# Hybrid decoder layer on 8 cores: scores ahead of decays at a head change, a split tanh, a phase boundary without a GpSimd drain, and a reordered prologue

### What is the reference?

```python
def layer(x, pos, s_gla, s_ret, mem_k, mem_v, ...):
    m, s_gla_new, s_ret_new = mixer_block(rmsnorm(x, g_pre_mix), ...)
    x = x + rmsnorm(m, g_post_mix)
    x = x + rmsnorm(cross_attn(rmsnorm(x, g_pre_xa), mem_k, mem_v, w_xq, w_xo), g_post_xa)
    hf = rmsnorm(x, g_pre_ffn)
    x = x + rmsnorm(jnp.square(jax.nn.relu(hf @ w_up)) @ w_down, g_post_ffn)

def mixer_block(h, ...):
    z = h @ w_in          # gq gk gv gr ga_low rq rk rv rg gate_a gate_b
    log_alpha = log_sigmoid(ga_low @ w_gla_a2 + b_gla_a) / 16
    o_g, s_gla_new = chunked_decay_linear_attn(gq * 128 ** -0.5, gk, gv, log_alpha, s_gla)
    o_g = rmsnorm(o_g, g_gla_head) * silu(gr)
    o_r, s_ret_new = chunked_decay_linear_attn(rotary(rq), rotary(rk) * 128 ** -0.5, rv, log_gamma, s_ret)
    o_r = groupnorm(o_r, g_ret_head) * silu(rg)
    merged = sigmoid(gate_a) * o_g + sigmoid(gate_b) * o_r
    return merged @ w_mix_out, s_gla_new, s_ret_new
```

### Which lines change?

- At the first gated unit of heads 1 to 3, ScalarE copies the retention queries and keys first and does the decays and exponentials after that; VectorE does the mask of the retention scores ahead of the new unit's first products.
- The tanh of 512 columns becomes two of 256; the second writes over its own half of the PSUM bank, where VectorE reads it. The bank is free after the second gate product instead of the first.
- Behind the tail, GpSimd no longer drains, and TensorE waits for none of the others; the others wait for a shorter list.
- In the prologue the copies and the low-rank matmuls come about two tiles later in the lists of ScalarE and TensorE, so that the sums of squares go ahead; w_ga is laid out in 128 rows on the host side and has a semaphore of its own; the first head weights are issued at tile 7 instead of 9.

```diff
-    def others(self, engine, e, n):
-        for o in self.of:
+    def others(self, engine, e, n, names=None):
+        for o in names or self.of:
...
         if t == "rA":
-            return d_u(c[1], c[2])
+            return d_w(c[1], c[2])
...
     def pe_mixer(pe):
         pe.wait_ge(*ld_cb("all"))
...
-                if t == min(4 * j + 3, 16):
-                    for i in range(max(0, t - 3), t + 1):
+                if t == min(4 * j + 6, 16):
+                    for i in range(4 * j, min(4 * j + 4, 17)):
                         pe.wait_ge(*hT_done(i))
+                    pe.wait_ge(*ld_ga("all"))
                     pe_chunk(pe, ("gal", j))
...
     def act_mixer(act):
...
-            if n and (n - 1) % 2:
-                hT_copy(act, n - 1)
-            for j in range(5):
-                if n == min(4 * j + 3, 16) and j:
-                    gal(act, j - 1)
+            if n > 3 and n % 2 == 0 and n < 18:
+                hT_copy(act, n - 3)
+            if n == 17:
+                hT_copy(act, 15)
+            if n in (8, 12, 16):
+                gal(act, n // 4 - 2)
+        gal(act, 3)
         gal(act, 4)
+        hT_copy(act, 17)
...
-                act.activation(out=m.T[j % 2][:], in_=b, func=AF.Tanh, scale=0.5).then_inc(*a_T.up(*c[1:]))
+                act.activation(out=m.T[j % 2][:, 0:256], in_=b[:, 0:256], func=AF.Tanh, scale=0.5).then_inc(*a_T.up(*c[1:], 0))
+                act.activation(out=b[:, 256:512], in_=b[:, 256:512], func=AF.Tanh, scale=0.5).then_inc(*a_T.up(*c[1:], 1))
...
             if w[1] == "R":
                 qkT()
+                if u is not None and u[1:] == ("G", 0) and u[0]:
+                    decays(act, u[0])
+                    expcum(act, u)
...
-            if u[1:] == ("R", 3) and u[0] < 3:
-                decays(act, u[0] + 1)
-                expcum(act, (u[0] + 1, "G", 0))
...
-            dve.wait_ge(*a_T(u, i))
+            dve.wait_ge(*a_T(u, i, 1))
...
-            dve.scalar_tensor_tensor(out=dst, in0=m.T[j % 2][:, 256:512], scalar=1.0, in1=dst, op0=ALU.add, op1=ALU.mult).then_inc(*d_w.up(u, i))
+            dve.scalar_tensor_tensor(out=dst, in0=b[:, 256:512], scalar=1.0, in1=dst, op0=ALU.add, op1=ALU.mult).then_inc(*d_w.up(u, i))
...
+        if u is not None and u[1:] == ("G", 0) and u[0]:
+            while pre:
+                pre.pop(0)()
         for c in qs:
             chunk_q(c)
...
-        pool.dma_start(out=m.wga[:], in_=w_ga.ap().rearrange("(k p) n -> p k n", p=128)).then_inc(*ld_cb.dma("all"))
+        pool.dma_start(out=m.wga[:], in_=w_ga.ap().rearrange("p (k n) -> p k n", k=8)).then_inc(*ld_ga.dma("all"))
...
-            if n == 9:
+            if n == 7:
                 load_w(pool, 1)
...
     def sync(sp):
...
-        phase.end(sp, "sp", 2)
+        phase.done(sp, "sp", 2)
+        phase.others(sp, "sp", 2, ("pe", "act", "dve"))
+        sp.wait_ge(*g_2("x", "f", *xo_order(3)[-1]))
         sp_ffn(sp)
...
     def gpsimd(pool):
...
-        phase.end(pool, "pool", 2)
+        phase.others(pool, "pool", 2, ("pe", "act", "dve", "sp"))
         pool_ffn(pool)
...
     def tensor(pe):
...
-        phase.end(pe, "pe", 2)
+        phase.done(pe, "pe", 2)
         pe_ffn(pe)
...
     def scalar(act):
...
-        phase.end(act, "act", 2)
+        phase.done(act, "act", 2)
+        phase.others(act, "act", 2, ("pe", "dve"))
         act_ffn(act)
...
     def vector(dve):
...
-        phase.end(dve, "dve", 2)
+        phase.done(dve, "dve", 2)
+        phase.others(dve, "dve", 2, ("pe", "act"))
         dve_ffn(dve)
```

More of the change, by code:

```diff
@@ L152, in emit @@
     memp = din("memp", [256, D])
-    w_in = din("w_inh", [8, D, D]); w_ga = din("w_ga", [D, 16])
+    w_in = din("w_inh", [8, D, D]); w_ga = din("w_ga", [128, 128])
     w_a2 = din("w_a2", [16, 512]); b_a = din("b_a", [1, 512])
@@ L338, in emit @@
     phase = Phases(sig)
-    ld_c = sig("ld_const"); ld_gp = sig("ld_premixrow"); ld_cb = sig("ld_constbf"); ld_x = [sig("ld_x%d" % i) for i in range(5)]
+    ld_c = sig("ld_const"); ld_gp = sig("ld_premixrow"); ld_cb = sig("ld_constbf"); ld_ga = sig("ld_gatelow"); ld_x = [sig("ld_x%d" % i) for i in range(5)]
     ld_w = [sig("ld_wslot%d" % i) for i in range(3)]; ld_gain = {a: sig("ld_gain" + a) for a in "GR"}
@@ L628, in pe_mixer @@
         pe.wait_ge(*ld_cb("all"))
-        order = list(range(17)) + [17, 18]
-        for n, t in enumerate(order):
+        for n in range(19):
+            t = n
             pe.wait_ge(*d_xn(t))
@@ L2331 @@
     shared = {
-        "w_inh": w_inh, "w_ga": np.ascontiguousarray(wi[:, O_GA:O_GA + 16]), "w_a2": f(w_gla_a2)[0], "b_a": f(b_gla_a)[0].reshape(1, 512),
+        "w_inh": w_inh, "w_ga": np.ascontiguousarray(wi[:, O_GA:O_GA + 16].reshape(8, 128, 16).transpose(1, 0, 2)).reshape(128, 128), "w_a2": f(w_gla_a2)[0], "b_a": f(b_gla_a)[0].reshape(1, 512),
         "g_gh": f(g_gla_head)[0].reshape(1, D), "g_rh": f(g_ret_head)[0].reshape(1, D),
```

### What did one profiled run look like?

How to read it: one execution, slowest core, us unless ns; L and a number is a source line. 1 busy time by engine, 2 the same in 40 slices (tenths; PEclk the granted TensorE clock), 3 DMA queues, 4 the chain that set the end, 5 groups by cost and what they waited for, 6 DMA issues and landing times.

```text
span 1794.0 us, 28711 instructions; the slowest of 8 cores (1779.8 to 1794.0 us)
## 1 busy us (share of the span) xinstructions
PE 1468.6 (82%) x8816; PEld 805.5 (45%) x8940; DVE 812.9 (45%) x1605; ACT 621.9 (35%) x1220; POOL 483.2 (27%) x685
## 2 busy tenths in 40 slices
PE   3579897889777978988686778777669999999997
PEld 1345454445444544545444444343224444545453
DVE  4366666656666567665443443534321130313040
ACT  3434252344333344433343454433411130313030
POOL 3232223223323243223532424351410201110102
PEclk9699998999899999999898989887889999999999
DMA  8753323222602342348573707274999201111100
GB/s 206 161 109 100 102 47 73 77 66 64 109 24 89 96 68 57 118 102 158 169 133 59 177 13 163 85 133 91 165 165 169 83 12 65 48 53 36 65 25 35
DMA packets 105771, 169.13 MB, mean 94 GB/s; under 512 B 7636, under 2 KB 59860, under 8 KB 105624
## 3 DMA queue, kind: packets, MB, share of 16 engines
q0 software_dynamic: 36496, 61.94, 22.2%
q1 hardware_dynamic: 69128, 105.36, 18.6%
HBM read 182.54 MB, written 46.66 MB: 128 GB/s over the span
## 4 chain that ended last, share of the span: by engine, by line
PE 59%; DVE 11%; issue 10%; DMA 7%; ACT 6%; POOL 4%; POOLq 2%; DVEq 1%; ACTq 0%; SPq 0%; another core or an unknown queue 0%
PE ps L485 17%; PE ps L2093 12%; PE ps L2187 12%; PE ps L1461 4%; PE ps L490 2%; DMA xscr<-t 2%; PE ps L2175 2%; POOLq L78 1%; DVE t L911 1%; PE ps L1491 1%; PE ps L1446 1%; DMA t<-mscr 1%; DMA t<-cmv 1%; PE ps L1530 1%; DVE t L951 1%
## 5 line engine op out<-in xcount | busy, mean ns | idle before, releaser
L485 PE MATMUL ps<-t 128*128 128x256 bf16 (+1 forms) x2664 | 453.3, 322 | 4.2 <-issue 1.8
L485 PEld LDWEIGHTS ps<-t 128*128 128x128 bf16 x2720 | 266.3, 100 | 155.7 <-issue 29.6
L2093 PE MATMUL ps<-t 128*128 128x384 bf16 (+1 forms) x1280 | 239.3, 350 | 17.6 <-POOLq L78 17.0
L1166 POOL TENSOR_SCALAR t<-t 128x1 f32<-128x1 f32 (+1 forms) x140 | 32.4, 232 | 670.2 <-ACT t L2203 383.4
L2187 PE MATMUL ps<-t 128*128 128x512 bf16 x939 | 207.9, 381 | 4.5 <-DVE t L2218 3.4
L2093 PEld LDWEIGHTS ps<-t 128*128 128x128 bf16 x1280 | 125.4, 98 | 129.5 <-issue 21.9
L2113 DVE SCALAR_TENSOR_TENSOR t<-ps,t 128x384 bf16<-128x384 f32 (+1 forms) x160 | 97.3, 610 | 150.9 <-ACT t L2105 150.9
L1220 POOL TENSOR_TENSOR t<-t 128x512 f32<-128x512 f32 x64 | 82.5, 1289 | 305.2 <-DVE t L965 304.5
L812 ACT ACTIVATE t<-ps 128x512 f32<-128x512 f32 x136 | 80.5, 592 | 205.9 <-PE ps L485 204.6
L2187 PEld LDWEIGHTS ps<-t 128*128 128x128 bf16 x960 | 94.3, 98 | 117.8 <-issue 6.2
L2105 ACT ACTIVATE t<-ps 128x384 bf16<-128x384 f32 (+1 forms) x160 | 85.1, 532 | 165.5 <-PE ps L2093 158.8
(11 more groups left out here) (163 smaller groups left out, 1980.3 us busy)
## 6 DMA issues: line engine op xcount, KB each, us to landing
t<-xp SPq DMA_DIRECT2D x32, 512.0 KB, 6.2
t<-w_inh POOLq DMA_DIRECT2D x8, 2048.0 KB, 18.2
xscr<-t SPq DMA_DIRECT2D x17, 512.0 KB, 5.1
t<-xscr SPq DMA_DIRECT2D x17, 512.0 KB, 3.7
t<-sgla SPq DMA_DIRECT2D x16, 512.0 KB, 7.2
oglas<-t SPq DMA_DIRECT2D x16, 512.0 KB, 3.2
t<-sret SPq DMA_DIRECT2D x16, 512.0 KB, 6.9
orets<-t SPq DMA_DIRECT2D x16, 512.0 KB, 3.4
```

The source lines that it names most:

```text
L485: mm = pe.matmul(out=bank(b)[:, off:off + w], lhsT=m.hT[:, k, c0 + i * 128:c0 + (i + 1) * 128], rhs=sl[:, k, w0:w0 + w], start=(k == 0), s ...
L2093: mm = pe.matmul(out=bank(up_bank(b, r))[:, 0:128 * T].rearrange("p (i t) -> p i t", i=T), lhsT=w[:, k, (f % 4) * 128:(f % 4) * 128 + 128] ...
```

### How long did it take before?

| what | value |
|---|---|
| time, median of 3 | 1794.56 us (1792.59 to 1801.54) |
| profiled execution | 1795.56 us; span 1794.0 us on its slowest core |
| spans of the 8 cores | 1779.8 to 1794.0 us; granted TensorE clock 0.927 to 0.930 |
| busy share | PE 82%, DVE 45%, ACT 35%, POOL 27% |
| chain that ended last | PE 59%, DVE 11%, issue 10%, DMA 7%, ACT 6%, POOL 4%, POOLq 2% |
| prologue | first normalised tile written at 10.6 us; last sum of squares begins at 74.3 us; first head's gate matmuls begin at 80.3 us |
| waits of PE for the copy of retention queries and keys (L547 <- L779), 140 to 960 us | 38.6 us in 12, longest 8.5 us |
| gate products on DVE, 140 to 960 us | L963 (one operand in PSUM) 127 of 414 ns; L965 (operands in SBUF) 127 of 579 ns |
| ScalarE activation of 256 columns out of PSUM, 140 to 960 us | L767, 60 of 380 ns |
| down projection of the first block | PE waits for t<-w_dn three times between 1360 and 1390 us; its last group of matmuls ends at 1391.8 us |

### What happened to the run time?

The kernel now needs 1.4% less time.

The changed kernel takes 1772.41 us (median; the kernel before beside it 1796.72 us), a ratio of 0.9864 with a 95% interval of 0.984 to 0.9887, so about 24 us faster. The profiled execution took 1770.16 us, with core spans of 1753.5 to 1768.6 us.

What follows compares the result with a forecast made beforehand. TensorE was taken to be held by ScalarE's order at changes of head, GpSimd's drain at the feed-forward, and w_ga and ScalarE's wait in the prologue. 18 + 8 + 8 - 2 = 32 us gave 1763 us, range 1748 to 1780.

Steps and rivals of the forecast that it cites:

- 18 at the changes of head: At three changes of head, TensorE's 8.36 us idle time gets filled with about 5 us of work; 6 us gained each.
- 8 at the feed-forward: Entry to the feed-forward: without GpSimd's drain (TensorE waits 17.01 us) w_down's stream ends some 8 us earlier.
- 8 in the prologue: Prologue: TensorE, held by w_ga until 19.25 us, and the sums come sooner; DMA caps the gain at 8 us.
- 2 for the split tanh: At 136 gates: ScalarE pays about 170 ns more, VectorE's second product about as much less; later bank release loses 2 us.
- The strongest way to no gain: At 136 gates, second tanh and later release delay state casts and chunk banks 0.25 us each: 34 us back, 1796 us.

### Why was the prediction right, and where its terms were off?

The forecast was 1763 us (1748 to 1780), 32 us faster, as the sum of 18 at the changes of head, 8 at the feed-forward, 8 in the prologue, less 2 for the split tanh. Measured were 1772.41 us against 1796.72, about 24 us faster. The direction and the three sources were right; the sum was too large by about 8 us, some 6 of them at the feed-forward and some 3.5 at the changes of head, less 1.5 that the split tanh did not cost.

**The main cause: the order of ScalarE's and VectorE's lists at the three changes of head.** Done alone, it took 14.5 us off the median span of the cores that kept a granted clock of 0.922 or more (1786.7 to 1772.2 us). The prediction said that the idle 8.36 us ahead of the retention scores would be filled with scores, one gate chunk, one value chunk and two updates, until the query product that frees the next bank. That is what the trace shows: the scores go on at once, the eight matmuls after them run at full clock (1.89 us instead of 3.62), and a stop of 3.44 us is left for the query product. From the last retention block of a head to the first gated block of the next it takes 20.2 to 20.4 us instead of 25.3 to 25.7. The term was 6 us for each change, and about 5 came by the next head's first gate product. With the two orders changed alone the three changes gain 16.3 us by the first gate product of the unit after that, and some 3.6 us of it are lost again elsewhere in the mixer (from its first gate product to its last 739.2 us instead of 751.9), 2.0 of them in a stretch whose granted clock changed with its place (last section). That loss the prediction did not have. One thing the prediction did not see: ScalarE's order alone gives only 8.9 of these 16.3 us, because with VectorE's old order the second update stops 5.21 us for the mask.

**The feed-forward: the term that was mis-sized.** The prediction took 8 us, the length of the time in which the DMA engines were nearly idle during GpSimd's drain, and had the stream of w_down end that much sooner. With the boundary changed alone, the stretch from the tail's last product to the end shrank by 2.5 us (510.4 to 507.9) and the core spans by 1.9. In the changed kernel the loads were indeed issued 11.7 us sooner (w_down's first 24.2 us after the tail's last product instead of 35.9, medians over the cores), but w_down's last piece landed only 3.5 us sooner (101.9 instead of 105.4). Two things lie between. The idle time, added up as the idle share of the 16 DMA engines from 15 to 50 us after the tail's last product, was 5.9 us on the median core and not 8; core 4, whose two slices had been read for all, had the most, 7.3 us. It did go (0.1 us in the changed kernel). But the stream now ends unevenly: in the last 10 us before the last piece of w_down lands, the engines stand idle for 4.1 us instead of 1.7 (medians over the cores), so that only some 3.5 of the 5.9 us are left. These are about those 10 us on core 4, first before, then after (the DMA share is the last number but one):

```profile
1378.00:1383.00 5.00, 3.61 (x16) 1.48 (x16) 0.00 (x0) 0.00 (x0) 0.00 (x0) 1.00 1.11 210
1383.00:1388.00 5.00, 3.56 (x15) 1.50 (x16) 0.00 (x0) 0.00 (x0) 0.00 (x0) 1.00 0.71 134
```

```profile
1345.00:1350.00 5.00, 4.08 (x14) 1.42 (x13) 0.00 (x0) 0.00 (x0) 0.00 (x0) 0.74 0.76 137
1350.00:1355.00 5.00, 3.60 (x17) 1.48 (x16) 0.00 (x0) 0.00 (x0) 0.00 (x0) 1.00 0.16 30
```

The kernel with the new boundary alone shows the same (0.0 us idle in the middle, 3.8 at the end); why the stream ends unevenly no run shows. Loads that were already in flight landed later: the last piece of w_up issued in the tail at 36.8 us instead of 32.5. The Trainium skill, page "DMA: Bandwidth & Descriptors", section "Issuing engines are not separate DMA queues", says that transfers started by different engines run on the same 16 DMA engines and interleave. The trace agrees, with the gain row on SyncE's queue landing 12.3 us after its issue among the weights, instead of 5.0 us (medians over the cores).

**The wait moved instead of going.** TensorE's 17 us behind the drain were not saved by 17 us because it ran into the next one: after four groups of the up projection no PSUM bank was free, VectorE standing at its first instruction of the feed-forward for the gain row (11.34 us of TensorE's time on one core). That stop is not on the path either: with the wait moved to the row's first use, the stop was gone, waits for w_down on that core rose from 5.8 to 15.2 us, and the first block ended 107.1 us after the tail's last product instead of 105.6 (medians over the cores, one execution). The first block is bound by the weights' stream.

**The prologue: the size was right, the reason half.** 8 us were forecast, and the prologue alone gave 7.2. The earlier start (TensorE begins at about 11 us instead of 18 to 19, no longer held by w_ga) is worth only 1 us by the 16th of the 19 tiles, since the sums then wait for rows of x while the DMA engines are busy. These are the stretches of the changed kernel, 40 to 60 us, core 6 (busy us of each engine, granted clock, DMA share, GB/s):

```profile
40.00:50.00 10.00, 1.62 (x16) 1.24 (x16) 3.17 (x3) 2.65 (x4) 1.29 (x3) 0.65 1.06 253
50.00:60.00 10.00, 1.01 (x8) 0.77 (x8) 3.08 (x3) 3.21 (x5) 1.48 (x4) 0.50 1.04 248
```

Most of the rest comes with the next two tiles, whose sums no longer stand in ScalarE's list behind a low-rank matmul just issued: from the 16th sum to the 18th it takes 5.6 us instead of 10.3. The last 2.3 us come between the 18th sum and the first gate product; what gave them is open. That it is the lists and not the earlier load of the first weights is read from these times; the two were not run apart.

**The tanh: as forecast.** 2 us lost were forecast, 0.5 us measured alone, with 1 inside the interval of its ratio. The added 166 ns of ScalarE for each gate fall into time in which it waited for TensorE, and VectorE's second product became 154 ns shorter. The strongest way to no gain, 0.25 us at each of 136 gates, did not come about.

### What carries over to other kernels?

Where engines go through their lists in order, look at a stop for what the releasing engine did just before: here the needed copy was ready to run and stood behind work that waited for a third engine, and both of TensorE's sources had to be reordered to get the whole gain. A wait that ends last is worth only the distance to the next one: before counting a drain or a barrier as won, find what the engine would meet next, and whether the stretch ends with a stream of loads. A gap in the DMA's busy share is worth its length only if the stream still ends as evenly as before; take its length from all cores, not from two slices of one, and look at the share in the stream's last microseconds too.

### What did the runs show of the hardware?

A stop of TensorE cost more than its length: after 8.36 us idle at the first change of head the granted clock was 0.50, the lower level of 1.2 GHz, from 282 to 287 us, and eight matmuls of 512 columns took 3.62 us; after the change the 8 us from the scores on had 0.97 and the same eight took 1.89 us. Where such a stretch of half clock falls may change with the start of the work: the stretch from the second gated block to the second retention block of a head took 25 us with a granted clock of 0.86 in head 2 and 21 us at 1.00 in head 3 before the change, and after it 21 us at 1.00 in head 2 and 25 us at 0.90 in head 3. That shift of some 4 us cancels, but with heads 0 and 1 the four stretches come to 94.9 us instead of 92.9 (medians over the cores). Stretches of each kernel on core 4, first before, then after:

```profile
523.00:548.00 25.00, 21.93 (x132) 12.39 (x134) 14.41 (x34) 6.99 (x12) 4.24 (x6) 0.86 0.29 95
716.00:737.00 21.00, 19.78 (x136) 11.70 (x138) 13.75 (x33) 6.98 (x12) 3.86 (x5) 1.00 0.33 110
```

```profile
503.00:525.00 22.00, 21.47 (x152) 13.61 (x153) 13.40 (x32) 7.65 (x18) 6.08 (x8) 1.00 0.47 137
687.00:712.00 25.00, 24.42 (x155) 14.84 (x158) 13.76 (x33) 8.04 (x18) 6.07 (x8) 0.90 0.41 121
```

GpSimd's drain behind the tail ended 1.7 us after the last load issued on its own queue had landed (34.2 and 32.5 us after the tail's last product, medians), though its last arithmetic was done some 27 us before; in the traces without that drain GpSimd issued its next loads at 23.2 to 24.0 us with those loads still in flight. The load of w_ga, 32 KB as it lies in SBUF, took 16.5 us from rows of 64 bytes and 9.7 us from rows of 512 bytes (medians over the cores, beside the prologue's other loads).
